# A hybrid decoder layer: ScalarE's order in the recurrence stages

## The chip, the cores and the metric

One Trainium2 chip, all eight cores, one batch element of 4096 tokens on each, no traffic between them. The metric is the device time of the slowest core. The engines are TensorE (PE in the profile), VectorE (DVE), ScalarE (ACT), GpSimd (POOL) and SyncE (SP, which here only issues transfers). Each works through its own instructions in the order in which they are written, and waits on semaphores for the others.

## The reference

Per token: an RMS norm of x (1024 wide), one projection to 4096 columns, then two branches of 512 columns each. The attention branch (aq, ak, av, gate ag) is a dilated sliding-window attention of eight heads. The recurrence branch (hq, hf, hi, gate hg) has four heads of 128:

```
f = lb + (1 - lb) * sigmoid(hf);  key = 1 - f;  query = silu(hq)
cum = cumsum(log f) within a chunk of 64
q_dec = query * exp(cum);  k_inv = key * exp(-cum)
o = mask(q_dec k_inv^T) v + q_dec S;   S = decay * S + k_end^T v   (carried over chunks)
```

Both outputs are RMS-normed per head, multiplied by silu of their gate, projected by w_out, added to x and RMS-normed again. The change touches the recurrence branch alone.

## The kernel before

The kernel has three phases on every core. The first (`pe_p`, `act_p`, `dve_p`, `pool_p`, `sp_p`), to about 579 us, projects x and computes the recurrence. The second is the attention, the third the output projection and the last norm.

The first phase runs eight stages `st` of 512 tokens; stage 3 is at 238 to 304 us. In each, TensorE makes 32 projections of eight matmuls (`proj`, L461): forget gates F, queries Q, values V, then the attention's aq, ak, av, then the gates G and ag. Three PSUM banks `pp` are used in turn, and each must be evicted by ScalarE or VectorE before the third projection after it. Between the projections from aq on, TensorE's order (L555 to L614) has for each recurrence head h: `k_tr` (L500, transposes `kinv` into the one PSUM tile `ptr`), `intra` (L509, scores into the one tile `pa`), `state_in` (L522, key times value into the one tile `pkv`), `outputs` (L532, into `po`), and `norm_sum` (L545, the sum of the squares over the head, again into `pa`).

ScalarE's order is written by hand (L782 to L845). For head h: `log_f` (L720), `decays` (L728: E2 = exp(-cum), E1 = exp(cum), gt = exp of the chunk's decay, a group of three that waits for VectorE's `CUM`), `keys_t` (L743: evicts `ptr` to `kT`, waits for `k_tr`), `square` (L750: `po` squared into the one tile `SQ`, waits for `outputs`), `norm` (L757: Ln of `pa` into `LNR`, which frees `pa`, then Exp in place). Between these stand the evictions of the attention's projections: `queries_a` (L684), `keys_a` (L677), `values_a` (L691).

VectorE (L1005 on) computes for each head `sums_of_log` (the scan L912, then four small ones up to `CUM` L927), `products` (L935: `kinv`, waits for E2), `masked` (L946, L947, reads `pa`), `states` (L966, four steps, reads `pkv`; the last writes `stC`), `scale` (L973, waits for the Exp of `norm`). Its written order has `sums_of_log(3)` ahead of `states(0)`, and `products(3)` behind `states(0)` and `masked(1)`. GpSimd computes `qdec` (L1067, waits for E1) and the scaled states `stB` (L1059).

What follows what, in the places that matter: `k_tr(h)` needs `kinv(h)` and `kT(h-1)` evicted, `state_in(h)` needs `kT(h)` and `states(h-1)`, `norm_sum(h)` needs `square(h)` and `pa` freed by the Ln of head h-1. In stage 0 the projections also wait for their weights, loaded by GpSimd's queue. In stage 7 two groups of loads for the second phase are issued from ScalarE: `first_keys_queries` (L703) ahead of `decays(1)`, `first_values` (L714) ahead of `norm(0)`.

Of the kernel before, what the change touches and what calls it, by code (L numbers as in the profile page):

```python
# [71 lines left out]
def build(S=4096):  # L72
# [31 lines left out]
    with stack:  # L104
# [513 lines left out]
        def act_p(e):  # L618
            def x_rstd(st):
                e.wait_ge(s_ss, 4 * (st + 1))  # L620
                e.activation(out=lnr4[:], in_=ss[:], func=AF.Ln, scale=1.0 / D, bias=eps_ap).then_inc(s_lnr, 1)
                e.wait_ge(s_lnr, st + 1)
                if st:
                    e.wait_ge(s_hn, 4 * st)
                e.activation(out=rstd[:], in_=lnr4[:], func=AF.Exp, scale=-0.5).then_inc(s_rstd, 1)
# [21 lines left out]
            def proj_of(st, k, u):  # L647
                e.wait_ge(s_pj, gidx(st, k, u) + 1)
                return bank_of(st, k, u)[:]

            def forget(st, h):
                t = proj_of(st, "F", h)
                if st:
                    e.wait_ge(s_kinv, 4 * st + h - 3)
                    e.wait_ge(s_LF, 4 * st + h - 3)
                e.activation(out=TH[:, h, :], in_=t, func=AF.Tanh, scale=0.5).then_inc(s_TH, 1)

            def query(st, h):
                t = proj_of(st, "Q", h)
                if st:  # L660
                    e.wait_ge(s_qdec, 4 * st + h - 3)
                e.activation(out=QS[:, h, :], in_=t, func=AF.Silu).then_inc(s_QS, 1)
# [14 lines left out]
            def keys_a(st, c):  # L677
                n = 4 * st + c
                t = proj_of(st, "ak", c)
                if st:  # L680
                    e.wait_ge(s_ko[c], 16 * st)
                e.activation(out=kst[c][:], in_=t, func=AF.Copy).then_inc(s_kst, 1)

            def queries_a(st, c):  # L684
                n = 4 * st + c
                t = proj_of(st, "aq", c)
                if st:
                    e.wait_ge(s_qo[c], 16 * st)
                e.activation(out=qst[c][:].rearrange("p (r m) -> p r m", r=4), in_=t.rearrange("p (m r) -> p r m", r=4), func=AF.Copy).then_inc(s_qst, 1)

            def values_a(st, j):  # L691
                n = 4 * st + j
                t = proj_of(st, "av", j)
                if n >= 2:
                    e.wait_ge(s_vo[n % 2], 16 * (n // 2))
                else:
                    e.wait_ge(s_zero, 5)
                dst = bass.AP(vst[n % 2], 0, [[768, 128], [192, 4], [128, 2], [1, 64]])
                e.activation(out=dst, in_=t.rearrange("p (c h e) -> p c h e", c=4, h=2), func=AF.Copy).then_inc(s_vst, 1)
# [3 lines left out]
            def first_keys_queries():  # L703
                for c in H4:
                    e.wait_ge(s_qo[c], 8 * NST)
                    e.wait_ge(s_ko[c], 8 * NST)
                for b in range(2):
                    e.wait_ge(s_vo[b], 16 * NST)
                e.wait_ge(s_roo, 16 * NST)
                e.wait_ge(s_pj, gidx(NST - 1, "V", 3) + 1)  # L710
                load_kq(e, 0)
                load_v4(e, 0)

            def first_values():  # L714
                e.wait_ge(s_pj, gidx(NST - 1, "ak", 3) + 1)
                e.dma_start(out=AM[:], in_=cst_d[:, C_AMASK:C_AMASK + 256]).then_inc(s_AM, 16)
                load_v16(e, 0)
                load_v1(e, 0)

            def log_f(st, h):  # L720
                i = 4 * st + h
                if i >= 3:
                    e.wait_ge(s_E1, i - 2)
                    e.wait_ge(s_Mt, 2 * (i - 2))
                e.wait_ge(s_TH, i + 1)
                e.activation(out=CUM[i % 3][:], in_=TH[:, h, :], func=AF.Ln, scale=lbA[:, h:h + 1], bias=lbB[:, h:h + 1]).then_inc(s_LF, 1)

            def decays(st, h):  # L728
                i = 4 * st + h
                e.wait_ge(s_CUM, i + 1)  # L730
                if i >= 2:
                    e.wait_ge(s_kinv, i - 1)
                e.activation(out=E2[i % 2][:], in_=CUM[i % 3][:], func=AF.Exp, scale=-1.0, bias=lnA[:, h:h + 1]).then_inc(s_E2, 1)  # L733
                if i >= 2:
                    e.wait_ge(s_qdec, i - 1)
                e.activation(out=E1[i % 2][:], in_=CUM[i % 3][:], func=AF.Exp).then_inc(s_E1, 1)  # L736
                e.wait_ge(s_ga, i + 1)
                if st:
                    e.wait_ge(s_U, 4 * (i - 3))
                    e.wait_ge(s_stB, 4 * (i - 3))  # L740
                e.activation(out=gt[:, h, :], in_=ga[:, h, :], func=AF.Exp).then_inc(s_g, 1)

            def keys_t(st, h):  # L743
                i = 4 * st + h
                e.wait_ge(s_kt, i + 1)
                if i >= 2:
                    e.wait_ge(s_pkv, i - 1)
                e.activation(out=kT[i % 2][:].rearrange("p c e -> p (c e)"), in_=ptr[:, 0:512], func=AF.Copy).then_inc(s_kT, 1)

            def square(st, h):  # L750
                i = 4 * st + h
                e.wait_ge(s_po, i + 1)
                if i:
                    e.wait_ge(s_sum, i)
                e.activation(out=SQ[:], in_=po[i % 2][:], func=AF.Square).then_inc(s_SQ, 1)

            def norm(st, h):  # L757
                i = 4 * st + h
                e.wait_ge(s_sum, i + 1)
                if i >= 2:  # L760
                    e.wait_ge(s_Y1, i - 1)
                e.activation(out=LNR[i % 2][:], in_=pa[:], func=AF.Ln, scale=1.0 / 128, bias=eps_ap).then_inc(s_LNR, 1)
                e.wait_ge(s_LNR, i + 1)
                e.activation(out=LNR[i % 2][:], in_=LNR[i % 2][:], func=AF.Exp, scale=-0.5).then_inc(s_Rr, 1)
# [17 lines left out]
            for st in range(NST):  # L782
                more = st + 1 < NST
                for h in H4:
                    forget(st, h)
                for h in H4:
                    query(st, h)
                log_f(st, 0)
                log_f(st, 1)
                if st == 0:  # L790
                    e.wait_ge(s_lnA, 1)
                decays(st, 0)
                log_f(st, 2)
                queries_a(st, 0)
                if not more:
                    first_keys_queries()
                decays(st, 1)
                queries_a(st, 1)
                keys_t(st, 0)
                log_f(st, 3)  # L800
                queries_a(st, 2)
                decays(st, 2)
                keys_t(st, 1)
                queries_a(st, 3)
                decays(st, 3)
                keys_a(st, 0)
                keys_t(st, 2)
                keys_a(st, 1)
                keys_a(st, 2)
                square(st, 0)  # L810
                keys_t(st, 3)
                keys_a(st, 3)
                if not more:
                    first_values()
                norm(st, 0)
                square(st, 1)
                values_a(st, 0)
                values_a(st, 1)
                norm(st, 1)
                if more and st:  # L820
                    x_rstd(st + 1)
                values_a(st, 2)
                square(st, 2)
                values_a(st, 3)
                norm(st, 2)
                square(st, 3)
                norm(st, 3)
                if st == 0:
                    x_rstd(st + 1)
                gate_h(st, 0)  # L830
                gate_h(st, 1)
                gate_h(st, 2)
                if more:
                    x_evict(st + 1, 0)
                gate_h(st, 3)
                if more:
                    x_evict(st + 1, 1)
                gate_a(st, 0)
                if more:
                    x_evict(st + 1, 2)  # L840
                gate_a(st, 1)
                if more:
                    x_evict(st + 1, 3)
                gate_a(st, 2)
                gate_a(st, 3)  # L845
# [968 lines left out]
```

## Time and profile before

| | us |
|---|---|
| runs (three) | 956.52, 1011.4, 1043.32; median 1011.4 |
| profiled execution | 956.59 |
| span of its slowest core (core 3); all cores | 955.0; 942.9 to 955.0 |
| busy on core 3: TensorE, ScalarE, VectorE, GpSimd | 847.5, 606.9, 594.1, 433.9 |
| mean granted TensorE clock, cores | 0.968 to 0.980 |

All rows below are of core 3 in the profiled execution. In a timeline a row is: start in us, duration in us, engine, line, operation, output<-inputs, shapes, how many in a row, and in brackets the idle time of the engine just before it and what ended it. The duration of a group of matmuls runs to the modelled end of the last one; the next can begin up to 0.16 us before that end.

### The profile page before, as it was taken

What the parts mean: (1) busy time and instruction counts of PE and PEld (TensorE: products, weight loads), DVE (VectorE), ACT (ScalarE), POOL (GpSimd) and SP (SyncE); (2) the same over time, 40 slices, a digit from 0 to 9 for tenths busy, and PEclk for the clock granted to TensorE, in tenths of its full rate; (3) what the DMA queues carried; (4) which work ended last, traced back from release to release, by engine and by line L of the source; (5) the groups of instructions that cost most, each with busy time, mean ns of one, the idle gap of its engine ahead of it and who ended that gap; (6) DMA issues with size and microseconds to landing.
All of it is one profiled execution on the core that took longest, in us unless ns stands there. A gap on an engine that the chain in (4) does not pass through costs nothing.

```text
span 955.0 us, 20336 instructions; the slowest of 8 cores (942.9 to 955.0 us)
## 1 busy us (share of the span) xinstructions
PE 847.5 (89%) x5792; PEld 455.9 (48%) x5792; DVE 594.1 (62%) x888; ACT 606.9 (64%) x966; POOL 433.9 (45%) x474
## 2 busy tenths in 40 slices
PE   2888989999999999999999787887798888899996
PEld 1344445445444444454454444554465565544443
DVE  5366385475475464653752522888876777787766
ACT  3455457466466565674574456988889889854444
POOL 5252355455366147255452464564686676500000
PEclk9999999999999999999999897988999999999999
DMA  9995523415215125124122456567775863689996
GB/s 186 175 212 130 142 67 106 116 45 147 70 58 165 45 73 150 38 89 144 40 73 57 117 144 178 100 143 166 208 190 152 191 163 81 192 233 309 301 324 252
DMA packets 126874, 137.85 MB, mean 144 GB/s; under 512 B 67120, under 2 KB 108848, under 8 KB 126256
## 3 DMA queue, kind: packets, MB, share of 16 engines
q1 hardware_dynamic: 106528, 107.85, 39.0%
q0 software_dynamic: 10112, 12.58, 8.3%
q10 hardware_dynamic: 10128, 16.12, 6.3%
q8 instruction: 52, 0.85, 0.4%
q14 instruction: 54, 0.44, 0.2%
HBM read 104.55 MB, written 42.47 MB: 154 GB/s over the span
## 4 chain that ended last, share of the span: by engine, by line
PE 61%; DVE 11%; ACT 10%; issue 10%; DMA 5%; ACTq 1%; POOL 1%; DVEq 1%; SPq 0%; another core or an unknown queue 0%; POOLq 0%
PE pp L473 25%; PE pO L1502 7%; PE pp L471 6%; PE pc L1449 6%; PE pc L1451 6%; DMA W_ak<-w_in 5%; PE psc L1471 4%; ACT P L1532 4%; DVE CUM L912 3%; ACT Pa L1532 1%; PE ptr L497 1%; DVE accF L1596 1%; DVE Y1b L1607 1%; DVE P L1579 1%; ACT E L733 1%
## 5 line engine op out<-in xcount | busy, mean ns | idle before, releaser
L1532 ACT ACTIVATE P<-psc 128x1024 bf16<-128x1024 f32 (+2 forms) x128 | 114.8, 955 | 17.3 <-PE psc L1471 17.1
L1067 POOL TENSOR_TENSOR qdec<-QS,E 128x512 bf16<-128x512 f32 x32 | 46.1, 1440 | 142.8 <-ACT E L736 106.9
L1471 PE MATMUL psc<-qTb,kTb 64*128 64x128 bf16 (+1 forms) x936 | 82.4, 290 | 25.9 <-ACT P L1532 15.5
L1502 PE MATMUL pO<-P,V 128*128 128x128 bf16 (+1 forms) x752 | 77.7, 250 | 11.2 <-ACT LNRb L1547 4.5
L1059 POOL TENSOR_SCALAR stB<-stS,gt 128x128 bf16<-128x128 f32 x96 | 56.3, 601 | 64.4 <-DVE stS L966 64.4
L904 DVE CAST Vt<-pp 128x512 bf16<-128x512 f32 x32 | 21.4, 686 | 102.1 <-PE pp L471 101.7
L1653 POOL TENSOR_SCALAR_AFFINE_SELECT P<-P 128x512 bf16<-128x512 bf16 x64 | 54.8, 861 | 61.9 <-ACT P L1532 61.9
L1075 POOL TENSOR_TENSOR yh<-Y,SG 128x512 bf16<-128x512 f32 x32 | 50.2, 1598 | 64.0 <-ACT SG L668 64.0
L1471 PEld LDWEIGHTS psc<-qTb,kTb 64*128 64x128 bf16 x936 | 43.3, 125 | 56.3 <-issue 51.0
L1502 PEld LDWEIGHTS pO<-P,V 128*128 128x128 bf16 x752 | 54.5, 105 | 32.8 <-issue 29.4
L1449 PE MATMUL pc<-WO,yT 128*128 128x512 bf16 x256 | 65.7, 379 | 0.0
L1451 PE MATMUL pc<-WO,yhl 128*128 128x512 bf16 x256 | 65.7, 379 | 0.0
L1709 ACT ACTIVATE junkc<-zt 128x1024 bf16<-128x1024 f32 x32 | 33.8, 1057 | 46.4 <-DVE zt L1735 46.4
L473 PE MATMUL pp<-hnT,W_aq 128*128 128x512 bf16 x256 | 60.9, 387 | 2.6 <-DMA W_aq<-w_in 1.8
L471 PE MATMUL pp<-W_av,hnT 128*128 128x512 bf16 x256 | 61.8, 385 | 0.8 <-DMA W_av<-w_in 0.8
L473 PE MATMUL pp<-hnT,W_ak 128*128 128x512 bf16 x256 | 60.8, 380 | 1.9 <-DMA W_ak<-w_in 1.9
L473 PE MATMUL pp<-hnT,W_G 128*128 128x512 bf16 x256 | 60.7, 386 | 1.2 <-DMA W_G<-w_in 1.1
L1579 DVE TENSOR_TENSOR P<-P,msk 128x1024 bf16<-128x1024 bf16 x64 | 48.0, 755 | 21.4 <-ACT P L1532 21.3
L1607 DVE SCALAR_TENSOR_TENSOR Y1b<-accF,CST,Rrb 64x512 f32<-64x512 f32 x64 | 59.5, 929 | 2.8 <-ACT Rrb L1551 1.8
L864 DVE SCALAR_TENSOR_TENSOR hn<-xt 128x1024 bf16<-128x1024 f32 x28 | 42.9, 1534 | 28.3 <-PE ptr L497 15.4
L1589 DVE COPY acc<-pO 128x1024 f32<-128x1024 f32 x32 | 38.7, 1219 | 33.8 <-PE pO L1502 33.8
L1735 DVE TENSOR_TENSOR zt<-pc,zt 128x512 f32<-128x512 f32 x64 | 43.1, 686 | 25.7 <-PE pc L1451 20.3
(154 smaller groups left out, 1910.4 us busy)
## 6 DMA issues: line engine op xcount, KB each, us to landing
zt<-x SPq DMA_DIRECT2D x32, 512.0 KB, 11.9
out<-zt SPq DMA_DIRECT2D x32, 512.0 KB, 11.8
xt<-x ACTq DMA_DIRECT2D x24, 512.0 KB, 6.2
V<-v_scr SPq DMA_DIRECT2D x14, 768.0 KB, 9.1
v_scr<-vst SPq DMA_DIRECT2D x32, 192.0 KB, 1.9
qk_scr<-qst SPq DMA_DIRECT2D x32, 128.0 KB, 2.4
qk_scr<-kst SPq DMA_DIRECT2D x32, 128.0 KB, 2.3
yh_scr<-yh SPq DMA_DIRECT2D x32, 128.0 KB, 5.3
```

Of the source, the lines that this page charges most:

```text
L471: ins = e.matmul(out=pp[b][:], lhsT=act[:, dc, u * 128:(u + 1) * 128], rhs=W[k][:, dc, :], start=(dc == 0), stop=(dc == 7))
L473: ins = e.matmul(out=pp[b][:], lhsT=W[k][:, dc, u * 128:(u + 1) * 128], rhs=act[:, dc, :], start=(dc == 0), stop=(dc == 7))
L1059: e.tensor_scalar(out=stB[i % 2][:, c, :], in0=src, scalar1=gt[:, h, c:c + 1], scalar2=None, op0=ALU.mult).then_inc(s_stB, 1)
L1075: e.tensor_tensor(out=yh[h][:], in0=Y1[h][:], in1=SG[:, h, :], op=ALU.mult).then_inc(s_yh, 1)
L1449: e.matmul(out=bank_c(n, dh)[:], lhsT=yT[:, c, n * 128:(n + 1) * 128], rhs=WO[:, c, cols], start=(c == 0), stop=False)
L1451: ins = e.matmul(out=bank_c(n, dh)[:], lhsT=yhl[st][:, h, j:512:4], rhs=WO[:, 4 + h, cols], start=False, stop=(h == 3))
L1471: ins = e.matmul(out=like(t[:, hh, col:col + w], qs[1]), lhsT=kTb[s % 2][hp, ks], rhs=query_ap(qTb[s % 2], hh * 64, *qs), start=True, stop ...
L1502: ins = e.matmul(out=out, lhsT=vb[:, hh * 64:hh * 64 + 128], rhs=like(prob(gp)[:, hh, col:col + w], dims), start=g in opens and n_ == 0, s ...
L1532: e.activation(out=cols_of(prob(g)[:], g), in_=cols_of(psc[ring_of_unit[g] % 2][:], g), func=AF.Exp, scale=0.125).then_inc(s_exp, 1)
L1579: e.tensor_tensor(out=t, in0=t, in1=m, op=ALU.mult).then_inc(s_mskD, 1)
L1607: e.scalar_tensor_tensor(out=Y1b[hp, :], in0=accF[n % 2][hp, hh, :], scalar=CST[hp, C_AW + c:C_AW + c + 1], in1=Rrb[hp, :], op0=ALU.mult, ...
L1653: ins = e.affine_select(out=same, in_=same, pattern=[[0, 2], [0, 2], [1, 128]], compare_op=ALU.is_ge, fill=0.0, base=0, channel_multiplier=-1)
```

## The change

Only the order of calls in ScalarE's program changes; every instruction, its waits and its buffers stay. The eviction of a transposed key is placed ahead of the attention eviction or the decays that stood before it, for heads 0, 1 and 2, one `keys_a(0)` moves ahead of `decays(3)`, and `square(3)` stands ahead of `norm(2)`. The other engines' programs are untouched.

```diff
                 decays(st, 1)
+                keys_t(st, 0)
                 queries_a(st, 1)
-                keys_t(st, 0)
                 log_f(st, 3)
+                keys_t(st, 1)
                 queries_a(st, 2)
                 decays(st, 2)
-                keys_t(st, 1)
                 queries_a(st, 3)
+                keys_t(st, 2)
+                keys_a(st, 0)
                 decays(st, 3)
-                keys_a(st, 0)
-                keys_t(st, 2)
                 keys_a(st, 1)
                 keys_a(st, 2)
                 square(st, 0)
...
                 square(st, 2)
                 values_a(st, 3)
+                square(st, 3)
                 norm(st, 2)
-                square(st, 3)
                 norm(st, 3)
```

## Rows read from the trace of the kernel before

**Rows 1.** The page of the profiled execution: busy time, share of the span, instructions.

```profile
PE 847.5 (89%) x5792; PEld 455.9 (48%) x5792; DVE 594.1 (62%) x888; ACT 606.9 (64%) x966; POOL 433.9 (45%) x474
```

**Rows 2.** Waits of TensorE from 20 to 570 us: total, times, longest.

```profile
PE ptr L506 <- ACT kT L748: 9.4, 7, 4.9
PE pkv L529 <- DVE stC L966: 6.8, 6, 1.2
PE pa L550 <- ACT SQ L755: 4.9, 8, 1.3
```

**Rows 3.** Chain of waits, 255 to 292 us (stage 3): start, us, what.

```profile
263.44 2.29 DVE CUM L912
...
268.55 1.22 DVE CUM L912
...
288.69 0.59 ACT SQ L755
```

**Rows 4.** Timeline of TensorE, 252 to 292 us (stage 3): start, duration, what, idle before.

```profile
261.89 1.89 PE L473 MATMUL pp<-hnT,W_aq 128*128 128x512 bf16 x8
264.31 0.38 PE L506 MATMUL ptr<-identb,kinv 128*128 128x128 bf16 x4 [0.53 <-ACT kT L748]
...
268.94 0.38 PE L506 MATMUL ptr<-identb,kinv 128*128 128x128 bf16 x4
...
272.62 0.38 PE L529 MATMUL pkv<-Vt,kT 128*128 128x128 bf16 x4 [1.10 <-DVE stC L966]
```

**Rows 5.** Timeline of ScalarE, 252 to 292 us, around the first two moves.

```profile
263.11 0.57 ACT L689 ACTIVATE qst<-pp 128x512 bf16<-128x512 f32 x1
263.59 0.58 ACT L748 ACTIVATE kT<-ptr 128x512 bf16<-128x512 bf16 x1
...
266.98 0.72 ACT L733 ACTIVATE E<-CUM,lnA 128x512 f32<-128x512 f32 x1 [1.62 <-DVE CUM L927]
...
268.23 0.57 ACT L748 ACTIVATE kT<-ptr 128x512 bf16<-128x512 bf16 x1
...
270.94 0.72 ACT L733 ACTIVATE E<-CUM,lnA 128x512 f32<-128x512 f32 x1 [1.65 <-DVE CUM L927]
```

**Rows 6.** Timeline of VectorE, 252 to 292 us.

```profile
267.94 0.69 DVE L935 SCALAR_TENSOR_TENSOR kinv<-TH,E 128x512 bf16<-128x512 f32 x1 [0.46 <-ACT E L733]
...
272.13 0.35 DVE L966 SCALAR_TENSOR_TENSOR stC<-stS,gt,pkv 128x128 f32<-128x128 f32 x1 [0.17 <-DVE stS L966]
...
273.06 1.69 DVE L935 SCALAR_TENSOR_TENSOR kinv<-TH,E 128x512 bf16<-128x512 f32 x1
```

**Rows 7.** Timeline of TensorE, same stretch, around the sum of head 3.

```profile
287.18 0.22 PE L542 MATMUL po<-qdec,stB 128*128 128x128 bf16 x1
287.24 1.89 PE L473 MATMUL pp<-hnT,W_G 128*128 128x512 bf16 x8
289.52 0.38 PE L550 MATMUL pa<-SQ,onesb 128*128 128x512 bf16 x1 [0.40 <-ACT SQ L755]
```

**Rows 8.** Timeline of ScalarE, 285 to 305 us, around the third move.

```profile
287.38 0.68 ACT L762 ACTIVATE LNR<-pa,CST 128x512 f32<-128x512 f32 x1
...
288.69 0.58 ACT L755 ACTIVATE SQ<-po 128x512 bf16<-128x512 f32 x1
290.05 0.69 ACT L762 ACTIVATE LNR<-pa,CST 128x512 f32<-128x512 f32 x1 [0.78 <-PE pa L550]
```

**Rows 9.** Timeline of TensorE, 63 to 96 us (stage 0).

```profile
84.96 3.10 PE L473 MATMUL pp<-hnT,W_G 128*128 128x512 bf16 x8 [1.06 <-DMA W_G<-w_in]
```

**Rows 10.** Timeline of TensorE, 210 to 232 us (stage 2).

```profile
223.37 0.38 PE L550 MATMUL pa<-SQ,onesb 128*128 128x512 bf16 x1 [0.68 <-ACT SQ L755]
```

**Rows 11.** Timeline of TensorE, 515 to 610 us (stage 7).

```profile
533.98 0.59 PE L506 MATMUL ptr<-identb,kinv 128*128 128x128 bf16 x4 [4.91 <-ACT kT L748]
...
543.31 0.39 PE L529 MATMUL pkv<-Vt,kT 128*128 128x128 bf16 x4
```

**Rows 12.** Timeline of VectorE, 515 to 610 us (stage 7).

```profile
541.80 0.35 DVE L966 SCALAR_TENSOR_TENSOR stC<-stS,gt,pkv 128x128 f32<-128x128 f32 x1 [0.17 <-DVE stS L966]
```

## The prediction, on record before the changed kernel was run

> **What bounds the kernel now.** I read the page first: TensorE is busy 847.5 us, 89% of the span, far above the others [rows 1]. So a change of ScalarE's order can only give back TensorE's idle time, and only where TensorE is on the chain. Next I read who TensorE waited for in the first phase, where the change is. Three waits repeat [rows 2]: the transposes of a key (L506) wait for the eviction of the key before, 9.4 us in 7 times; the state products (L529) wait for VectorE's last state, 6.8 us in 6 times; the norm's sum (L550) waits for the square, 4.9 us in 8 times. The change aims at the first and the third. The first is seven rows: 4.91 us in stage 7 [rows 11], and 4.5 us in stages 1 to 6 together, of which stage 3's 0.53 is typical [rows 4]. The third is 0.40 us in each of stages 1, 3, 4, 5 and 6 [rows 7] and 0.68 in stage 2 [rows 10], 2.7 us for head 3; the other 2.2 us are head 2's sums in stages 0 and 7, behind `square(2)`, which does not move.
>
> Then I read the chain of waits through stage 3, which says what each idle time is worth [rows 3]. In the first half of a stage it does not run through `kT`. It runs through VectorE's scans, with ScalarE's E2 between them, then through the states of head 0 to the state products of head 1. In the second half it runs along TensorE without a break up to `norm(2)`, `square(3)` and the sum of head 3. So one half of the change works beside the chain, the other on it.
>
> **Part 1, the evictions of transposed keys.** `kT(0)` starts at 263.59 because `queries_a(1)` was put ahead of it at 263.11 [rows 5]: swapping them brings it 0.48 us forward. The transposes of head 1 start at 264.31, 0.14 us after its end (263.59 + 0.58 = 264.17) [rows 4, 5], and would start at 263.8, where the projection before them is just finished. The idle 0.53 goes. What is late next: `k_tr(2)`. It starts at 268.94; the eviction of `kT(1)` that it waits for ended at 268.80 (268.23 + 0.57), and its other input, `kinv(2)`, ended at 268.63 (267.94 + 0.69) [rows 4 to 6]. That product waits for E2(2), which starts at 266.98 when VectorE's CUM comes, ScalarE having stood idle 1.62 us before it; ScalarE's work ahead of it is about 1 us longer than before (one more eviction of 0.48, and one that shifted), which fits into that idle time. So `kinv(2)` does not move, and with the 0.24 us that a result of ScalarE took to reach TensorE in the same stage (288.69 + 0.58 = 289.27 to 289.52) [rows 7, 8] `k_tr(2)` starts at 268.9 as before. The gap of 0.5 us reappears there, now released by VectorE. One projection later the state products of head 1 wait for `stC`, ready at 272.48, and start at 272.62 [rows 4, 6]. `states(0)` stands behind `sums_of_log(3)` on VectorE, and nothing in that chain waits for `kT` or for an attention eviction. So 272.62 stays 272.62: the part is worth **0 us** in stages 1 to 6. Its bounds: nothing at all, or 0.48 in each, 2.9 us, if VectorE's chain followed TensorE.
>
> The postponed evictions cost nothing either: `queries_a(1)` and `queries_a(2)` end about 0.5 us later, and their banks are wanted only by the third projection after their own, while a projection takes 1.73 us (1.89 less the overlap of 0.16) [rows 4, 7]; their transfers on SP's queue leave later by as much, and what waits for them (the rotation's reload) comes at the end of the stage.
>
> Moving `keys_t(2)` and `keys_a(0)` ahead of `decays(3)` adds a real wait: on ScalarE, E2(3), E1(3) and gt(3) now queue behind TensorE's `k_tr(2)`. By the rows it ends at 269.3 (268.9 + 0.38), `kT(2)` starts at 269.4, `keys_a(0)` at 269.9, and ScalarE is free at 270.4; `decays(3)` starts when CUM(3) comes, 270.94 [rows 5]. There are 0.5 us to spare, and behind that 1.1 us more, since E2(3) ends at 271.66 and `kinv(3)` starts at 273.06 in VectorE's own order [rows 6]. Cost **0**.
>
> In stage 7 the chain does pass through `kT(0)`: TensorE stands 4.91 us for it [rows 11], because ScalarE issues loads ahead of `decays(1)`. Here the 0.48 us come through, and they last: the state products of head 1 start at 543.31 with no wait [rows 11], while their `stC` was ready at 542.15 (541.80 + 0.35) [rows 12], 1.1 us of slack. **-0.5 us**.
>
> **Part 2, the square ahead of the norm.** Now `values_a(3)`, Ln(2) at 287.38, Exp(2), `square(3)` at 288.69, and the sum at 289.52 [rows 7, 8]. After: ScalarE is free at 287.38; `po` of head 3 is complete at 287.40 (287.18 + 0.22) [rows 7]; a result of TensorE reaches ScalarE in 0.15 us (289.52 + 0.38 = 289.90 to the Ln at 290.05) [rows 7, 8]. So `square(3)` runs from 287.55, and 0.49 us later (the issue distance between evictions, 263.11 to 263.59, 0.48 [rows 5]) Ln(2) from 288.04 to 288.72. The sum needs both the square, ready at 288.13 + 0.24, and the bank `pa`, free at 288.72 + 0.24 = 288.96. TensorE is through with the G projection at 287.24 + 1.89 - 0.16 = 288.97 (the 0.16 is the overlap with a modelled end: 287.18 + 0.22 against the start at 287.24 [rows 7]). The sum moves from 289.52 to 288.97, **0.55 us**, with a margin of 0.01 us against the bank. The bounds of this are 0, if Ln(2) now holds the bank till 289.5, and 0.55. I take 0.55, since every time in it is of the same instructions in the same stage. Five such stages are 2.75 us, and stage 2 gives 0.68 + 0.16 = 0.84: together **-3.6 us**. What follows keeps it: Ln(3), the gates and the transposes of the next x all hang on this sum or on TensorE, the next stage's scans begin with its V projection, so its whole chain moves along. `scale(2)` gets its Exp 0.65 us later and nobody waits for it; the wait of `square(3)` for `po` holds Ln(2), whose only takers are the sum and `scale(2)`.
>
> The new order has Square between two Ln and Exp pairs. The Trainium skill, "ScalarE: Activation LUTs", section "Table sets: the hidden batching unit", says to batch calls by table set and puts a switch at about 2.7 us. If Square lay in another set than Ln that would be an estimated 5.4 us in each stage, but the old order already has Ln, Exp, Square, Ln with no load between them [rows 8], so by the rows it adds none.
>
> Stage 0 is paced by the weights: G waits 1.06 us for its own [rows 9], which takes up what is gained ahead of it, and `keys_t(2)` there holds `decays(3)` until ak's weights are in, before that same wait. **0 us**.
>
> **The sum.** 956.6 - 3.6 - 0.5 = **952.5 us**, 0.4% less than the profiled execution's own time. That execution agrees with the lowest of the three runs shown (956.52); their median of 1011.4 is 5.7% above it, and I forecast for executions like the profiled one.
>
> **The rivals.**
> (a) The bank takes the place of the square: Ln(2), held behind `square(3)`, frees `pa` only when the sum began before. For it: the margin of 0.01 us. Against it: the arithmetic of rows 7 and 8 would have to be 0.5 us off. Then only stage 7 gains: 956.1.
> (b) VectorE's chain is less fixed than it looks, and part 1 pays its 0.48 us in six stages too. For it: the scan of head 2 takes 2.29 us and that of head 3 1.22 [rows 3], so its length does depend on something running beside it. Against it: nothing in it waits for what moves. 952.5 - 2.9 = 949.6. On the same matter the Trainium skill, "SBUF — State Buffer", section "Who interferes with whom", has only VectorE and GpSimd contend for a port. ScalarE's moved evictions would then neither lengthen nor shorten a scan, which leaves the sum where it is.
> (c) Slower: the new wait bites. `decays(3)` stands behind `keys_t(2)`, which stands behind TensorE's `k_tr(2)`. It decides once `k_tr(2)` comes over 0.5 + 1.1 = 1.6 us later than now, then one for one. If TensorE ran two projections later at that point (3.5 us), 1.9 us a stage would come through, six times 11.4: 952.5 + 11.4 = 963.9. For it: in stage 7 TensorE is late by several microseconds [rows 11]. Against it: in stages 1 to 6 TensorE waits for VectorE there, it is never late.
>
> **Chances.** Forecast 0.70 (its own range 950.5 to 954.5), (a) 0.12, (b) 0.08, (c) 0.04; 0.06 for what stages 0 and 7, where loads set the time, may do on the slowest core. The range runs from 948.5, below (b), to 958.0, above (a) by about the 0.3% by which such executions differ. A measurement of this kernel tells about 2%, 19 us, from no change; none of the cases is that far off. Faster 0.01, same 0.96, slower 0.03.
>
> **What would show it.** In the profile after: the wait of L550 for the square falls from 4.9 us in 8 times to about 2.2 in 2; the wait of L506 for `kT` in stages 1 to 6 is gone and about 0.5 us a stage stands before the next transposes, released by `kinv`; the wait of L529 for `stC` is still 1.1 us a stage; a stage is 0.55 us shorter; ScalarE is idle before `kT(2)` and not longer than before ahead of E2(3). Wrong would be a wait of L550 released by LNR (a), a shorter wait for `stC` (b), or E2(3) with no idle time ahead of it (c).

## The result, and the profile after

| us | before | after |
|---|---|---|
| median of 20 executions each | 956.33 | 950.77 |
| ratio, 95% interval | | 0.9952, 0.994 to 0.9964 |
| profiled execution | 956.59 | 950.82 |
| spans of the cores | 942.9 to 955.0 | 941.6 to 949.2 |

The kernel is 0.5% faster, under the 2% that the prediction called "same"; the forecast was 952.5, 0.4% below. Runs in which one die had a lower clock are left out of every ratio here but not out of the medians, so a ratio is not quite the quotient of the medians beside it. All rows of after are of core 1, its slowest, where no other core is named.

I read the page first, its line of busy times:

```profile
PE 845.3 (89%) x5792; PEld 455.0 (48%) x5792; DVE 594.6 (63%) x888; ACT 608.8 (64%) x966; POOL 433.4 (46%) x474
```

The counts are those of [rows 1], and the shares moved by a point at most: work was neither taken away nor added, so the gain must be idle time of TensorE. The view of TensorE's waits from 20 to 570 us (total, times, longest) says which:

```profile
PE pkv L529 <- DVE stC L966: 7.8, 8, 1.3
...
PE ptr L506 <- ACT kT L748: 3.6, 3, 3.1
PE ptr L506 <- DVE kinv L935: 3.6, 6, 0.9
PE pa L550 <- ACT SQ L755: 2.9, 2, 1.6
```

Beside [rows 2]: the wait for the square went from 8 times to 2, which are head 2's sums in stages 0 and 7. The wait for `kT` went from 9.4 us to 3.6. But a new row stands there, the same transposes waiting for `kinv`, 3.6 us in 6 times, and the wait for `stC` is longer, 7.8 for 6.8. Most of what the moved key evictions took out of one row came back in two others.

**Stage 3, where the square moved.** ScalarE's timeline and then TensorE's, around the sum of head 3 (start, duration, what, idle before):

```profile
288.15 0.60 ACT L755 ACTIVATE SQ<-po 128x512 bf16<-128x512 f32 x1
288.64 0.68 ACT L762 ACTIVATE LNR<-pa,CST 128x512 f32<-128x512 f32 x1
289.42 0.63 ACT L764 ACTIVATE LNR<-LNR 128x512 f32<-128x512 f32 x1
```

```profile
287.78 0.22 PE L542 MATMUL po<-qdec,stB 128*128 128x128 bf16 x1
287.84 1.89 PE L473 MATMUL pp<-hnT,W_G 128*128 128x512 bf16 x8
289.56 0.38 PE L550 MATMUL pa<-SQ,onesb 128*128 128x512 bf16 x1
```

`po` is complete at 288.00, the square starts 0.15 us later, the Ln 0.49 us behind it, and the bank is free at 288.64 + 0.68 + 0.24 = 289.56 (0.24 us is what the prediction read as the way from ScalarE to TensorE). The projection ends at the same time, 287.84 + 1.72, and the sum starts there with no idle time noted. From the last small matmul of `po` to the sum are now 1.78 us; in [rows 7] they were 2.34. That is the 0.55 us of the forecast, and the margin of 0.01 us between bank and TensorE is as small as it was worked out.

The chain of waits through the stage (start, us, what) shows the same from its other side:

```profile
264.03 2.30 DVE CUM L912
...
269.15 1.22 DVE CUM L912
...
272.73 0.36 DVE stC L966
...
288.00 1.73 PE pp L473 x8
```

`SQ`, which stood in it at 288.69 [rows 3], is gone: from the state products of head 1 to the end the chain is TensorE alone.

**Stage 3, where the keys moved.** TensorE and ScalarE again, earlier in the stage:

```profile
264.42 0.38 PE L506 MATMUL ptr<-identb,kinv 128*128 128x128 bf16 x4
...
269.48 0.38 PE L506 MATMUL ptr<-identb,kinv 128*128 128x128 bf16 x4 [0.54 <-DVE kinv L935]
...
273.22 0.38 PE L529 MATMUL pkv<-Vt,kT 128*128 128x128 bf16 x4 [1.17 <-DVE stC L966]
```

```profile
263.70 0.57 ACT L748 ACTIVATE kT<-ptr 128x512 bf16<-128x512 bf16 x1
264.18 0.58 ACT L689 ACTIVATE qst<-pp 128x512 bf16<-128x512 f32 x1
...
267.58 0.72 ACT L733 ACTIVATE E<-CUM,lnA 128x512 f32<-128x512 f32 x1 [1.14 <-DVE CUM L927]
...
271.53 0.72 ACT L733 ACTIVATE E<-CUM,lnA 128x512 f32<-128x512 f32 x1 [0.43 <-DVE CUM L927]
```

The key is evicted ahead of the attention's query, and the transposes of head 1 start with no wait where they had 0.53 us [rows 4]. One head later the same gap stands, 0.54 us, released by `kinv`; and the wait for `stC` is 1.17 for 1.10. ScalarE's idle time before E2(2) fell from 1.62 [rows 5] to 1.14, and before E2(3) there is 0.43 left, so the wait that the change adds costs nothing here. VectorE's scan of head 2, 2.30 us in the chain above, has this row of GpSimd beside it; the scan ends 1.09 us behind it:

```profile
263.96 1.28 POOL L1067 TENSOR_TENSOR qdec<-QS,E 128x512 bf16<-128x512 f32 x1 [3.75 <-ACT gt L741]
```

### The profile page after: what moved, and what is told of

It reads as the page before. It is cut to its first block, busy times and chain, and to the rows that moved or that the text cites. A ratio compares the mean times of both kernels' runs of the same rounds, so it can differ in the third digit from the quotient of the medians.

```text
span 949.2 us, 20336 instructions; the slowest of 8 cores (941.6 to 949.2 us)
## 1 busy us (share of the span) xinstructions
PE 845.3 (89%) x5792; PEld 455.0 (48%) x5792; DVE 594.6 (63%) x888; ACT 608.8 (64%) x966; POOL 433.4 (46%) x474
## 4 chain that ended last, share of the span: by engine, by line
PE 59%; DVE 12%; ACT 10%; issue 10%; DMA 6%; ACTq 1%; POOL 1%; DVEq 1%; SPq 0%; POOLq 0%
PE pp L473 25%; PE pO L1502 7%; PE pc L1449 6%; PE pc L1451 6%; PE pp L471 5%; DMA W_aq<-w_in 4%; PE psc L1471 4%; DVE CUM L912 4%; ACT P L1532 4%; ACT Pa L1532 1%; PE ptr L497 1%; ACT E L733 1%; DVE accF L1596 1%; DVE Y1b L1607 1%; DMA v_scr<-vst 1%
## 5 line engine op out<-in xcount | busy, mean ns | idle before, releaser
L471 PE MATMUL pp<-W_V,hnT 128*128 128x512 bf16 x256 | 58.2, 386 | 2.2 <-DMA W_V<-w_in 2.2
L864 DVE SCALAR_TENSOR_TENSOR hn<-xt 128x1024 bf16<-128x1024 f32 x28 | 46.3, 1653 | 21.8 <-PE ptr L497 15.4
```

Of the source, the lines that this page charges most:

```text
L471: ins = e.matmul(out=pp[b][:], lhsT=act[:, dc, u * 128:(u + 1) * 128], rhs=W[k][:, dc, :], start=(dc == 0), stop=(dc == 7))
```

## The experiments

A total can't place half a microsecond, so each profile is also read by stages. A stage ends with the norm sum of head 3 (L550); given is the median over the eight cores. "Stage 7" runs from the end of stage 6 to the first matmul of the attention. On the chip of each group of runs the kernel before was timed beside them.

| kernel | median, us | ratio, 95% | end of stage 0 | stage 1 | stages 2 to 6 | stage 7 |
|---|---|---|---|---|---|---|
| before, profile shown | 956.33 | | 87.95 | 68.46 | 331.90 | 88.24 |
| after | 950.77 | 0.9952 (0.994 to 0.9964) | 89.77 | 66.46 | 328.88 | 86.08 |
| *chip 14* (before 956.08) | | | | | | |
| square_only | 951.33 | 0.9956 (0.994 to 0.9973) | 88.38 | 66.39 | 328.82 | 86.49 |
| keys_only | 955.82 | 1.0 (0.9985 to 1.0016) | 88.55 | 68.23 | 331.93 | 89.97 |
| split_norm | 952.03 | 0.9957 (0.994 to 0.9974) | 89.69 | 66.77 | 328.88 | 87.07 |
| states_early | 955.05 | 0.9999 (0.9985 to 1.0013) | 88.28 | 67.49 | 332.17 | 89.38 |
| *chip 6* (before 954.16) | | | | | | |
| before_again, one run | 956.24 | | 89.03 | 67.91 | 331.91 | 88.25 |
| after_again | 952.98 | 0.9985 (0.9972 to 0.9999) | 87.80 | 66.71 | 328.86 | 87.06 |
| scan_early | 957.38 | 1.003 (1.0012 to 1.0048) | 88.38 | 67.79 | 334.34 | 86.02 |
| loads_later | 949.25 | 0.9948 (0.9931 to 0.9965) | 87.07 | 66.96 | 328.89 | 86.37 |
| *chip 15* (before 955.12) | | | | | | |
| after_third | 952.08 | 0.9964 (0.9947 to 0.9981) | 88.56 | 67.20 | 328.84 | 86.61 |
| square_again | 951.48 | 0.9967 (0.9946 to 0.9988) | 88.60 | 66.70 | 328.85 | 87.48 |
| keys_again | 954.39 | 0.9989 (0.9974 to 1.0004) | 89.56 | 67.45 | 331.90 | 87.33 |
| loads_later_again | 950.52 | 0.9942 (0.9923 to 0.9962) | 89.96 | 66.78 | 328.84 | 85.31 |

The column of stages 2 to 6 is the instrument: the medians of the four profiles of kernels with the old square agree in it within 0.03 us (331.90 to 331.93), and those of the eight with the square ahead of the Exp and VectorE's order unchanged within 0.07 (328.82 to 328.89). In all twelve TensorE's granted clock was 1.00 (2.4 GHz) throughout these stages.

### One half of the change at a time

The square alone:

```diff
                 values_a(st, 3)
+                square(st, 3)
                 norm(st, 2)
-                square(st, 3)
```

> Only the square of head 3 is put ahead of the norm of head 2; the evictions of the transposed keys stay where they were. Theory (the square's move is all of the steady gain): stages 2 to 6 together take 328.9 us as with the whole change (before: 331.9), time about 953 us or 0.996 to 0.9965 of before, and the waits of the key transposes for kT stay at 0.5 to 1.3 us in each of stages 1 to 6. Rival (the key evictions carry part of it): stages 2 to 6 take about 331, ratio 0.998 or more. Stage 7 should keep its 0.5 us wait for the eviction and take longer than with the whole change by 0.5 us if that is all the key move gives there, by about 2 us if the difference seen between the two profiled executions (88.2 against 86.1, medians of cores) belongs to it.

And the rest of the change, with the square left behind the norm:

```diff
                 decays(st, 1)
+                keys_t(st, 0)
                 queries_a(st, 1)
-                keys_t(st, 0)
...
                 values_a(st, 3)
                 norm(st, 2)
                 square(st, 3)
```

> Only the key evictions are moved ahead; the square of head 3 stays behind the norm of head 2. Theory: stages 2 to 6 together 331.9 us, unchanged to 0.1; the idle time before the transposes of head 1 moves to those of head 2 (released by kinv) and the wait of the state products for stC stays at 1.1 to 1.2; the time gains only what stage 7 gives, 0.5 us, ratio 0.9995. Rival (VectorE's chain follows): stages 2 to 6 take 329.5, ratio 0.997. Second rival: stage 7 alone gives 2 us, ratio 0.998.

The square alone gives 0.9956 and 328.82 in stages 2 to 6, the keys alone 1.0 and 331.93. By the two columns the square is worth all of the 3.0 us (forecast 0.84 + 4 x 0.55 = 3.04), and the keys nothing. TensorE's timeline says why. Keys alone, core 0:

```profile
270.29 0.38 PE L506 MATMUL ptr<-identb,kinv 128*128 128x128 bf16 x4 [0.53 <-DVE kinv L935]
...
274.02 0.38 PE L529 MATMUL pkv<-Vt,kT 128*128 128x128 bf16 x4 [1.16 <-DVE stC L966]
...
290.91 0.38 PE L550 MATMUL pa<-SQ,onesb 128*128 128x512 bf16 x1 [0.39 <-ACT SQ L755]
```

Square alone, core 0:

```profile
266.88 0.38 PE L506 MATMUL ptr<-identb,kinv 128*128 128x128 bf16 x4 [0.53 <-ACT kT L748]
...
275.18 0.38 PE L529 MATMUL pkv<-Vt,kT 128*128 128x128 bf16 x4 [1.10 <-DVE stC L966]
...
291.52 0.38 PE L550 MATMUL pa<-SQ,onesb 128*128 128x512 bf16 x1
```

With the keys the 0.53 us stands before head 2's transposes and is released by `kinv`; without them it stands before head 1's and is released by `kT`. The wait for `stC` behind both is there in either. Only the last row differs in what it costs. The second rival of keys_only, 2 us from stage 7, falls too: its stage 7 took 89.97 us beside 88.24 of the kernel before.

Both halves were timed once more beside the whole change on another chip.

> The square of head 3 ahead of the norm of head 2 alone, a second time, on the same chip as the whole change. If the key evictions are worth their 0.5 us in stage 7 only, it is 0.0005 above the whole change, which cannot be told from it; if they harm, it is below it by more than 0.002.

> The key evictions alone, a second time, on the same chip. Theory: no gain, ratio 0.9995 to 1.0, stages 2 to 6 in 331.9 us.

The halves stand as before: 0.9967 and 0.9989, stages 2 to 6 again 328.85 and 331.90. The square alone (951.48) and the whole change (952.08) can't be told apart there.

### Is it the bank?

Rival (a) was that Ln(2), now behind the square, holds `pa`. Its Ln and Exp were parted, so that the bank is freed first and the square comes between them:

```diff
                 values_a(st, 3)
-                square(st, 3)
-                norm(st, 2)
+                norm_ln(st, 2)
+                square(st, 3)
+                norm_exp(st, 2)
```

> The whole change, but the norm of head 2 is taken apart: its Ln first, then the square of head 3, then its Exp. The Ln frees the bank pa 0.6 us earlier. Theory (the bank has a margin of about 0.01 us and TensorE is the bound): the same stage length as with the whole change, stages 2 to 6 in 328.9 us, ratio 0.995. Rival (the bank already holds the sum up a little): up to 0.1 us a stage less, 328.4.

ScalarE of core 1:

```profile
291.04 0.68 ACT L762 ACTIVATE LNR<-pa,CST 128x512 f32<-128x512 f32 x1
291.61 0.60 ACT L755 ACTIVATE SQ<-po 128x512 bf16<-128x512 f32 x1
292.09 0.64 ACT L767 ACTIVATE LNR<-LNR 128x512 f32<-128x512 f32 x1
```

The Ln comes first and the bank is free about half a microsecond sooner, and stages 2 to 6 stay at 328.88; the ratio, 0.9957, is that of the square alone. So with both square and bank early TensorE itself is the bound, and there is nothing more to be had at this sum.

### What is behind the wait for `stC`?

If VectorE's chain is what keeps the keys from paying, then moving that chain should move the stage. VectorE takes the states of head 0 ahead of the last scan:

```diff
                 products(st, 2)
+                states(st, 0)
                 sums_of_log(st, 3)
-                states(st, 0)
```

> The whole change, and on VectorE the states of head 0 ahead of the sums of log f of head 3. Theory (the chain through VectorE's order sets the start of head 1's state products, so that the key move is worth nothing there): the wait of L529 for stC disappears (1.1 to 1.2 us a stage), but the sums of head 3 and so kinv(3) come 1.8 us later and the transposes of head 3 wait for kinv by 0.5 to 1.3 us instead; net 0 to 0.6 us less a stage, ratio 0.991 to 0.995. Rival (something else holds the state products): the wait stays 1.1 us with another releaser and the stage is longer.

The wait for `stC` is gone, as expected, but stages 2 to 6 took 332.17 in the median, 3.3 us more than after. TensorE, core 2:

```profile
267.66 0.38 PE L506 MATMUL ptr<-identb,kinv 128*128 128x128 bf16 x4 [0.54 <-DVE kinv L935]
...
274.56 0.38 PE L506 MATMUL ptr<-identb,kinv 128*128 128x128 bf16 x4 [1.93 <-DVE kinv L935]
...
275.33 3.46 PE L473 MATMUL pp<-hnT,W_ak 128*128 128x512 bf16 x8
```

and VectorE of the same core, then GpSimd:

```profile
270.76 1.05 DVE L924 TENSOR_TENSOR ga<-Mt 128x4 f32<-128x4 f32 x1 [0.17 <-DVE Mt L920]
```

```profile
270.53 1.26 POOL L1067 TENSOR_TENSOR qdec<-QS,E 128x512 bf16<-128x512 f32 x1
```

I had expected 0.5 to 1.3 us before `k_tr(3)`; it was 1.93 in stage 3 and 1.50 to 1.59 in stages 2, 4, 5 and 6. The scan and all behind it is late by the four states put ahead of it, and in stage 3 one of its small operations fell beside GpSimd's `qdec` and took 1.05 us, where it takes 0.16 in after. It ends at 271.81, within 0.02 us of `qdec` (271.79). A part of the miss is that term: I had counted VectorE's operations with the durations that they had in their old places.

The other part is TensorE's clock. Over stages 2 to 6 all cores wait 11.8 to 11.9 us in sum, where they wait 9.4 to 9.5 in after, and four of them (1, 4, 6, 7) took 331.3 to 331.4 us, just these 2.4 us more. On the other four the granted clock fell to 0.50 (1.2 GHz) once, behind the wait of 1.93 us: the projection in the last row above took 3.46 us instead of 1.89, and these cores took 333.0 us. No core took the median's 332.17.

The other way was to bring the long scan of head 2 forward:

```diff
                 sums_of_log(st, 1)
-                products(st, 1)
                 sums_of_log(st, 2)
+                products(st, 1)
```

> The whole change, and on VectorE the sums of log f of head 2 ahead of the product of head 1. The scan then runs in the 1.1 us in which VectorE waits for E2(1), and beside no GpSimd instruction: 1.2 us instead of 2.3. Theory (VectorE's chain sets the start of head 1's state products): kinv(1) comes about 1.3 us later and the transposes of head 1 wait for it by about 1.2 us, but kinv(2) and stC come 2 us earlier, so the 0.5 and 1.2 us of waits behind it go: net 0.5 us less a stage, stages 2 to 6 in 326.5, ratio 0.992. Rival (the wait moves to another place and nothing is won): 328.9 or more, ratio 0.995.

This is slower, 1.003, and stages 2 to 6 took 334.34 where 326.5 was expected. VectorE, core 2:

```profile
263.14 1.22 DVE L912 TENSOR_TENSOR_SCAN CUM<-RST,CUM 128x512 f32<-128x512 f32 x1
...
264.96 1.50 DVE L927 TENSOR_TENSOR CUM<-CUM,Mt 128x256 f32<-128x256 f32 x1
```

GpSimd, and TensorE, core 2:

```profile
264.88 1.29 POOL L1067 TENSOR_TENSOR qdec<-QS,E 128x512 bf16<-128x512 f32 x1 [3.76 <-ACT gt L741]
```

```profile
267.31 0.38 PE L506 MATMUL ptr<-identb,kinv 128*128 128x128 bf16 x4 [2.02 <-DVE kinv L935]
...
274.73 0.38 PE L529 MATMUL pkv<-Vt,kT 128*128 128x128 bf16 x4 [0.48 <-DVE stC L966]
```

The scan did fall from 2.30 to 1.22 us. But `qdec` is not gone, it came down on L927 instead (1.50 for 0.42), `products(1)` came later, and TensorE waits 2.02 us for `kinv(1)`, one head sooner than before. The wait for `stC` fell from 1.17 to 0.48 only. But the waits are the smaller part of the loss of 5.5 us: in stages 2 to 6 they sum to 10.8 to 11.6 us, 1.3 to 2.2 more than in after. The rest, 3.6 to 4.2 us, is TensorE working more slowly: three times on every core the granted clock fell to 0.50 behind the wait for `kinv(1)`. In stage 4 of core 2:

```profile
333.82 0.38 PE L506 MATMUL ptr<-identb,kinv 128*128 128x128 bf16 x4 [2.34 <-DVE kinv L935]
...
334.59 3.48 PE L473 MATMUL pp<-hnT,W_aq 128*128 128x512 bf16 x8
```

Both experiments show that VectorE's chain sets this part of the stage, since moving it moved TensorE's waits; neither found an order that shortens them, and gathering them into one wait of about 2 us made TensorE slower as well.

### What of stage 7, and of the rest?

In stage 7 ScalarE issues loads between two evictions, and TensorE waits behind them for `kT`. The loads `first_keys_queries` were moved behind `decays(1)` and the first key:

```diff
-                if not more:
-                    first_keys_queries()
                 decays(st, 1)
                 keys_t(st, 0)
+                if not more:
+                    first_keys_queries()
                 queries_a(st, 1)
```

> The whole change, and in stage 7 the first group of loads is issued by ScalarE behind decays(1) and keys_t(0) instead of ahead of them. Theory (TensorE's long wait for kT in stage 7 is ScalarE issuing loads): the wait of 2.6 to 4.8 us for kT goes, the same issue time then holds log_f(3), the eviction of kT(1) and decays(2), and 1 to 3 us of it come back as a wait of the transposes of head 2; stage 7 up to the attention 85 us instead of 86, ratio 0.994. Rival: all of it comes back, 86 us, ratio 0.995.

949.25 us, against 952.98 for the whole change beside it. ScalarE and TensorE of core 6:

```profile
529.43 0.60 ACT L689 ACTIVATE qst<-pp 128x512 bf16<-128x512 f32 x1 [4.17 <-issue]
```

```profile
530.18 3.48 PE L473 MATMUL pp<-hnT,W_ak 128*128 128x512 bf16 x8 [1.97 <-ACT qst L689]
...
537.24 0.38 PE L529 MATMUL pkv<-Vt,kT 128*128 128x128 bf16 x4 [1.07 <-DVE stC L966]
```

The wait for `kT`, 3.19 us on that core and chip with the whole change, is gone. A part of it comes back where I had not expected it, as 1.97 us of a projection that waits for a bank whose eviction (`qst`) is now behind the loads, and that projection took 3.48 us at a granted clock of 0.50. The transposes of head 2, where I had expected 1 to 3 us, wait for nothing on cores 4 and 6; on the other six cores they wait 1.43 us. Core 2:

```profile
531.93 0.38 PE L506 MATMUL ptr<-identb,kinv 128*128 128x128 bf16 x4 [1.43 <-DVE kinv L935]
```

It was timed once more on the other chip.

> The whole change with the first group of loads of stage 7 issued behind decays(1) and keys_t(0), a second time. It was 0.0037 below the whole change on the last chip, though stage 7 was shorter by only 0.7 us (median of the cores). Theory: it keeps 0.7 to 1 us, 0.001 below the whole change here; if 0.003 comes again, the place of these loads matters to more than the cores' median shows.

950.52 us, ratio 0.9942, beside 0.9964 for the whole change. In both groups this version has the lowest time of all; against the whole change the intervals are apart on chip 6 and overlap on chip 15, and its stage 7 is 0.7 and 1.3 us shorter. The ratio is 0.0022 below the whole change's, where 0.001 was expected; the intervals hold both. Over the 16 cores of its two profiles the median from the end of stage 6 to the first norm sum of stage 7 is 56.14 us, over the 24 of the whole change 57.27. It beats the kernel before in both groups, and the whole change in one; in the other the two can't be told apart.

### How well does a total repeat?

The same two kernels were run again, on two other chips.

> The whole change, unchanged, for a second profiled execution and more times. Stages 2 to 6 in 328.9 us, ratio 0.9955 as before. If stage 1 and stage 7 scatter with the arrival of transfers, some cores show a stage 1 above 67.5 us where the rotation on GpSimd begins more than 10.7 us after the first F projection of stage 1; if the order itself gives the 2 us, all stay near 66.5 and 86.

> The kernel before, unchanged, for a second profiled execution. Stages 2 to 6 should take 331.9 us again. Open is why stage 1 (68.5 us, median of the cores) and stage 7 up to the attention (88.2) were 2.0 and 2.2 us longer than with the change (66.5 and 86.1), when the swap of square and norm should give 0.55 and the key move 0.5. Theory: scatter of one execution, in which the rotation tables and the loads of stage 7 arrived late on all cores; then some cores of this execution show a stage 1 of 67 us and a stage 7 of 86 to 87 with the old order too. Rival: it belongs to the order; then all cores stay at 68 and 88 or more.

> The whole change, a third time, because its ratio to the kernel before came out as 0.9952 and as 0.9985 on two occasions, while stages 2 to 6 took 328.9 us in both. Expected between the two, 0.996 (3.6 to 4.1 us less). Theory: what differs between occasions is the slowest core's stages 0, 1 and 7, which wait for transfers.

The ratio of the same kernel was 0.9952, 0.9985 and 0.9964. The first two intervals do not overlap, and yet stages 2 to 6 took 328.88, 328.86 and 328.84. So what differs lies in stages 0, 1 and 7, where transfers set the time. Stage 0 ended anywhere from 84.5 to 94.7 us. With the old order, too, single cores of before_again took 66.88 us in stage 1 and 85.47 in stage 7, so that the 68.5 and 88.2 of the first profile are not fixed by the order. Stage 1 took 66.3 to 69.0, and before_again has nearly all of that span in one execution. Core 3, GpSimd, then VectorE:

```profile
116.33 1.16 POOL L1084 TENSOR_TENSOR rab<-RT,CS 128x512 f32<-128x512 bf16 x1 [15.71 <-DMA CS<-cs_scr]
...
121.29 2.08 POOL L1090 TENSOR_TENSOR rab<-RT,CS 128x512 f32<-128x512 bf16 x1
```

```profile
122.58 0.82 DVE L920 COPY Mt<-CUM 128x8 f32<-128x8 f32 x1
123.57 1.22 DVE L924 TENSOR_TENSOR ga<-Mt 128x4 f32<-128x4 f32 x1 [0.17 <-DVE Mt L920]
```

Core 0 of the same execution, where the tables came earlier:

```profile
120.09 0.16 DVE L924 TENSOR_TENSOR ga<-Mt 128x4 f32<-128x4 f32 x1 [0.17 <-DVE Mt L920]
```

On core 3 the rotation tables `CS` arrive so that GpSimd's rotation begins 12.55 us after the stage's first projection, and it runs beside VectorE's small operations, which take 0.82 and 1.22 us; the stage takes 69.02. On core 0 it begins 8.87 us after, the same operations take 0.17 (at 119.74 us) and 0.16, and the stage takes 66.88. So the lengthening is GpSimd's, and it follows the arrival of a transfer.

Parted at the sum of head 0, stage 1 shows what is the change and what is not. From that sum to head 3's it takes 11.86 to 11.87 us with the old square, on all 32 cores of four profiles, and 11.30 to 11.31 with the new, on all 48 of after, after_again, after_third, square_only, square_again and split_norm: 0.56 us. The part ahead of it has the same minimum in both, 55.00, and a median of 56.03 with the old, 55.54 with the whole change and 55.19 with the square alone. By that last part the stage is shorter than the forecast's 0.55 us explains. It goes with the rotation in both orders alike. Where GpSimd's rotation begins less than 9.4 us after the stage's first projection, the part ahead of the sum has a median of 55.02 us with the old order (7 cores) and 55.03 with the new square (25); where it begins 10.7 to 11.7 us after, 56.21 (8 cores) and 55.99 (7). With the old order the rotation began later: 10.9 us in the median of 32 cores, beside 9.3 of 48. Whether that is the scatter of the loads, or the new order has a hand in when they come, no run here tells apart.

## Why the prediction was right, and where it missed

**The square and the norm: right in mechanism and size.** 0.84 + 4 x 0.55 = 3.04 us was worked out for stages 2 to 6, 3.0 was measured, in twelve profiles. In stage 1, 0.55 was worked out and 0.56 measured behind the sum of head 0. Stage 7 was given nothing for it, a small miss of the sum: the way from head 2's sum to head 3's took 2.68 us (median of 32 cores) with the old square and 2.53 (24 cores) with the whole change, so 0.15 us was left out. The worked-out times came out in place: square 0.15 us behind `po`, Ln 0.49 behind it, bank and TensorE together at 289.56. Nor is there a table load between the square, the Ln and the Exp: none stands between the three rows of ScalarE shown for stage 3. Where this kernel does load a table, ahead of the gates at 291.52 us, the load took 1.28 us and the next activation began 0.02 us behind it, so the 2.7 us of the prediction's side remark is not what a switch took here.

**Rival (a)** falls by the forecast's own sign, no wait of L550 for LNR in after, and by split_norm, where an earlier bank gave nothing. Both times at the sum are still within 0.01 us of each other in after, so that the forecast held by a narrow margin, as it said.

**The keys: right that they are worth nothing in stages 1 to 6.** By stages 2 to 6 keys_only stands at 331.93 beside 331.90, so rival (b), 2.9 us, falls. The scan of head 2 took 2.30 us, for 2.29, with other evictions of ScalarE beside it. That is the rule of the Trainium skill, "SBUF — State Buffer", section "Who interferes with whom": only VectorE and GpSimd contend. The trace agrees with its other half too: the lengthened 1.05, 1.50 and 1.22 us above each have an operation of GpSimd beside them.

**A detail of it missed.** The wait for `kT` in stages 1 to 6 was to be gone. On every core two small ones are left, 0.20 us in stage 2 and 0.37 in stage 4, and on four cores one of 0.38 to 0.93 in stage 1. They cost nothing, for the wait for `stC` follows, but the step took stage 3 for all stages: its 0.53 us was called typical, and in stages 1, 2 and 4 of the kernel before the wait was 1.32, 0.69 and 0.85.

**Rival (c)**, that `decays(3)` queues behind the key, was to show as E2(3) with no idle time ahead. In stages 1 to 6 it has 0.34 to 0.61 us on every core of after (0.43 in stage 3, where 0.5 was worked out), so the rival falls there. In stage 0 its sign is there on all eight cores, and in stage 7 on six. In neither do the transposes of head 3, which need what follows from E2(3), wait: the wait is real in these two stages, and no cost of it shows.

**Stage 7: the 0.48 us is there, its survival only in part.** TensorE's wait is the issue time of the four loads of V on ScalarE and what stands between them and the eviction's end. On core 3 of before that is 4.28 + 0.63 = 4.91; after the change, on core 5, 4.62 + 0.14 = 4.76:

```profile
527.10 4.28 ACTq L1348 DMA_DIRECT2D V<-v_scr  x4
```

```profile
522.76 4.62 ACTq L1348 DMA_DIRECT2D V<-v_scr  x4
```

```profile
529.50 0.58 PE L506 MATMUL ptr<-identb,kinv 128*128 128x128 bf16 x4 [4.76 <-ACT kT L748]
```

Where the loads began late, by up to 0.75 us, the wait is longer by as much. With that counted, what is left is 0.62 to 0.64 us on all 32 cores of the four profiles with the keys in their old place, and 0.13 to 0.15 on all 48 of the six with the new: 0.49 us. The issue itself took 2.2 to 5.2 us from core to core.

The step that failed is the slack of 1.1 us at the state products of head 1 [rows 11, 12]. The prediction took it for a feature of the order; it was made by TensorE's clock on the one core that was read. From the start of E2(1) to the end of `stC` VectorE's chain takes 10.61 to 10.63 us on all 80 cores, so only TensorE's side can vary. Of the 9.33 us that TensorE took from the transposes of head 1 to these state products on core 3 of before, 5.5 were at a granted clock of 0.50, behind the wait of 4.91 us. On core 5 of the same execution, after a wait of 4.89, only 3.4 were, the same way took 8.33, and `stC`, ready at 541.06, was used at 541.23, 0.17 us later, where a bare hand-over takes 0.14 to 0.15: no slack. The projection behind the transposes of head 1, core 3 and then core 5:

```profile
535.06 3.60 PE L473 MATMUL pp<-hnT,W_aq 128*128 128x512 bf16 x8
```

```profile
533.97 3.06 PE L473 MATMUL pp<-hnT,W_aq 128*128 128x512 bf16 x8
```

With the keys in their old place 9 of the 32 cores have no slack at all (0.16 us or less). With the change the start is earlier and VectorE's chain takes a part of it back on most cores. Core 1 of after, where 3.0 us were at the lower clock:

```profile
539.43 0.38 PE L529 MATMUL pkv<-Vt,kT 128*128 128x128 bf16 x4 [0.51 <-DVE stC L966]
```

At the norm sum of head 0, with the issue time and its late start taken off, the 48 cores are 0.24 us ahead of the 32 in the median. So the term of -0.5 us was an upper bound that I gave as the value, and about half of it came. The totals can't show it: keys_only came at 1.0 and keys_again at 0.9989.

**Stage 0** was put at nothing. The runs can't tell more: its end scatters by 10 us over cores, and its median in after is 1.8 us later than in before, with the same weights to wait for.

**The total** hit 952.5 within the scatter of the medians (950.77, 952.98, 952.08). The worked-out gain of 4.1 us stands beside 4.6, 1.4 and 3.4 us by the three ratios (of about 955 us), with intervals of 3.4 to 5.7, 0.1 to 2.7 and 1.8 to 5.1: the second lies below it. By the parts read above, 3.0, 0.56 and 0.15 us belong to the square and about 0.24 to the key of stage 7, 4.0 us in sum; the rest is the scatter of stages 0, 1 and 7. How large that is, the two executions of the result show. Their slowest cores differ by 5.8 us: 2.9 in stages 2 to 6, 2.6 in stage 1, where the rotation began 12.2 us after the first projection on the one and 8.1 on the other, 4.2 in stage 7, where the same loads took 4.28 and 2.58 us to issue, and -4.0 in stage 0. That the total came so close is in part luck.

## What to carry to other kernels

Before reordering to remove a wait, follow the chain of waits from it to the next place where two engines meet: a wait whose successor waits for another engine anyway (here `kT` before `stC`) moves and pays nothing, one with only the bound engine behind it (here the square before the sum) pays in full. Where a gain is half a microsecond a stage, measure it in the stretches without transfers, here stages 2 to 6, which repeat to 0.07 us while the total scatters by some microseconds; and look at the cores one by one, for a median can lie between two groups. A slack read behind a long wait of TensorE may be made by its lower clock there: compare it on several cores before building on it. And when VectorE's order is moved, ask what GpSimd runs at the new place before using an operation's old duration.

## What was unexpected of the hardware

VectorE's smallest operations can cost as much as a large one beside GpSimd: `ga`, four elements a partition, took 0.16 us alone, 1.05 beside `qdec` and 1.22 beside the rotation, and the copy of eight elements 0.17 and 0.82. The operation ended with GpSimd's, within 0.02 us in states_early. Moving a wait of TensorE can cost more than the wait: behind waits of 1.9 to 2.3 us in states_early and scan_early the granted clock fell to 0.50 in some stages and not in others, in states_early on four cores of eight, and a projection took 3.46 us instead of 1.89. The issue of the same four loads on ScalarE took from 2.2 to 5.2 us over all cores and profiles, and in each profile it differed by more than 1 us from core to core. And two sets of runs on different chips gave ratios of one pair of kernels, 0.9952 and 0.9985, whose 95% intervals do not meet.
